# Bidirectional chunked scans in a hybrid encoder: cumulated sums spread over the partitions by transfers from a scratch in memory, four head buffers, and every head's two directions added on GpSimd

## The chip, the cores and the metric

The kernel runs on one core of one Trainium2 chip, in one launch. The metric is the device time in microseconds, the median of the runs. TensorE, VectorE, ScalarE and GpSimd run their own instruction streams and wait for each other on semaphores; SyncE (SP) issues the loads.

## The reference

Two layers work on x of 512 positions by 1024. Each layer normalizes x, projects it by one combined matrix, and feeds three mixers in parallel: dilated attention with 8 heads, a bidirectional state-space scan with 16 heads, and a short gated convolution. An output projection and a feed-forward part with a convolution follow. The change concerns the scan. Cut to what matters, for one direction:

```python
X = (xs * dt[..., None]).reshape(b, c, t, g, e, p)
a_cs = jnp.cumsum((dt * a).reshape(b, c, t, g, e), axis=2)
seg = a_cs[:, :, :, None] - a_cs[:, :, None, :]
decay = jnp.exp(jnp.where(lower, seg, -jnp.inf))
cb = jnp.einsum('bclgn,bcsgn->bclsg', Cc, Bc)
y_diag = jnp.einsum('bclsge,bcsgep->bclgep', cb[..., None] * decay, X)
...
y_off = jnp.einsum('bclgn,bcgepn->bclgep', Cc, s_in) * jnp.exp(a_cs)[..., None]
return (y_diag + y_off).reshape(b, s, h, p)
...
y = y_fwd + y_bwd + d_skip.astype(f32)[:, None] * xs
```

Positions are cut into four chunks of 128. For each head and direction the cumulated sum `a_cs` is needed twice over: once with the position along the free axis on all 128 partitions (to subtract the column of the other position), once as exp(a_cs) on the 64 partitions of the head's channels.

## The kernel before

All activations lie transposed, channels or features on the partitions and the 512 positions along the free axis. Every weight matrix comes in chunks of 128 x 1024. SP loads a chunk into one of two raw buffers (`load`, L307); ScalarE rounds it to the high part (`w_high`, L453); VectorE or GpSimd subtracts that from the raw chunk to get the low part (`low_after`, L747 on VectorE; `w_low`, L360 on GpSimd); TensorE then runs one tile, 8 blocks of three matmuls high x high, high x low, low x high with 512 columns each (L1080 to L1082). The high part of chunk n+2 is made once tile n is done, the load of chunk n+2 is issued once the low part of chunk n is made.

The order of the work is written out by hand for each engine. After the attention come 28 **slots**, one weight chunk each: 12 of the short convolution (`sc`), 8 of the gate z (`z`), 8 of the first half of the output projection (`o1`). The scan is laid into these slots, in two groups of 8 heads:

```python
SLOTS = CHUNKS[POS["sc", 0]:POS["o2", 0]]
GROUP_AT = (2, 14)
ROWS_AT = {GROUP_AT[h // 8] + 3 + h % 8: h for h in range(SSD_HEADS)}
PAIR_AT = {GROUP_AT[t // 4] + 5 + 2 * (t % 4): t for t in range(SSD_HEADS // 2)}
```

So heads 0 to 7 have slots 5 to 12, heads 8 to 15 slots 17 to 24, and pair t of heads 2t and 2t+1 has slots 7, 9, 11, 13, 19, 21, 23 and 25. In slots 0 to 26 the low weights are made on VectorE (L747).

What a head goes through:

- TensorE, in the middle of the head's tile (`row_sums`, L1241): two matmuls with a selector column spread over 128 columns put the head's cumulated sums, forward and backward, on all partitions in banks 2 and 3. The sums themselves are made once per layer (`cumulate`), copied to `CS` in a high and a low half.
- VectorE (`seg`): the **subtract** (L822) reads the banks and takes off the columns `AS`, for both directions in one instruction of 128 x 1024; the **clamp** (L825) follows.
- ScalarE: exp of the sums out of the banks into `EA` (L606), and the **matrix exp** of the head's buffer (L609).
- VectorE (`weigh`): the **multiply** by the masked products `CB` (L829).
- GpSimd, for even heads only (`add_directions`): the **add** of the two directions (L391).
- TensorE (`within`, L1255), at the end of the pair's slot: for each chunk the even head's sum, and the odd head's two directions one after the other, times `XT`. Before it `from_states` (L1268).
- VectorE (`combine`): L833 and L840 read PSUM, L841 adds; GpSimd (`add_backward`, L395) adds the backward part, later the gate z (`gate`, L400) and sums of squares (L373, L375).

A head's buffer (`head_e`) holds both directions, 4 KB per partition. There are three: two in `E` and one in `SQ`, taken in turn.

In a slot VectorE does, in this order: subtract and clamp of the slot's head; mask and state work of the group; what the slot's tile needs (`sc`: L968, L973, or L979 to L983; `o1`: L986); the multiply; the low weights; the combine of the slot's pair; the taps of the short convolution (L997) or the scaling of z (L1006); in slots 20 to 25 the low part of the scan's output (L739). GpSimd's order in a slot: the low part of the short convolution (L416), scaled states (L385), the add, `add_backward`, gates, sums of squares.

Of the kernel before, what the change touches and what calls it, by code (L numbers as in the profile page):

```python
# [10 lines left out]
P = 128  # L11
# [16 lines left out]
DIR = 32  # L28
# [106 lines left out]
def build_trunk(nc, a):  # L135
# [18 lines left out]
    def sem(name, per=0):  # L154
# [5 lines left out]
    SEL = sb("selectors", [P, 64], F32R)  # L160
# [35 lines left out]
                ("cs", 62, [P, SEQ], F32R), ("exp_cs", 64, [P, 2, 2, 384], F32), ("cb", 70, [P, 2, SEQ], F32),  # L196
# [12 lines left out]
    XT, SIN, BT, CS, EA, CB, E = (rm[n] for n in ("x_tok", "s_in", "b_tok", "cs", "exp_cs", "cb", "e"))  # L209
    HEAD_E = (E[:, 0, :, :], E[:, 1, :, :], SQ[:, :, :])  # L210
# [23 lines left out]
    sel_done, eps_done = sem("sel_done"), sem("eps_done")  # L234
# [35 lines left out]
    def head_e(h):  # L270

        return HEAD_E[h % 8 % 3]

# [13 lines left out]
    def _(sp):  # L287
# [67 lines left out]
    def _(pool):  # L355
# [33 lines left out]

# [14 lines left out]
        for layer in range(DEPTH):  # L404
# [7 lines left out]
            for s, (kind, i) in enumerate(SLOTS):  # L412
# [9 lines left out]
                if s in ROWS_AT and ROWS_AT[s] % 2 == 0:  # L422
# [25 lines left out]
    def _(act):  # L448
# [81 lines left out]
        for layer in range(DEPTH):  # L530
# [68 lines left out]
            for s, (kind, i) in enumerate(SLOTS):  # L599
                if s in ROWS_AT:  # L600
                    h = ROWS_AT[s]
                    half = slice(64 * (h % 2), 64 * (h % 2) + 64)
# [14 lines left out]
                if s == 0:  # L617
# [3 lines left out]
                    sc.activation(CS[0:64, :], BANK[0:64, 2, :], ACT.Copy).then_inc(cs_hi.handle, 1)  # L621
# [83 lines left out]
    def _(dve):  # L705
# [125 lines left out]
        def combine(t):  # L831
# [3 lines left out]
            dve.wait_ge(*ea_done.at(2 * t + 2))  # L835
# [13 lines left out]
        def state_in(n):  # L849
# [6 lines left out]
            if grp:  # L856
                dve.wait_ge(*t_read.at(4))
# [7 lines left out]
        for layer in range(DEPTH):  # L865
# [628 lines left out]
```

## Time and profile before

| | us |
|---|---|
| median of 3 runs | 1684.28 |
| lowest, highest | 1684.26, 1684.72 |
| the profiled execution's own time | 1684.64 |
| its span on the engines | 1682.9 |
| TensorE busy | 1659.0 |
| VectorE busy | 1001.9 |
| GpSimd busy | 687.4 |
| ScalarE busy | 679.8 |

The profile is one execution. The page gives each engine's busy time; other views list instructions by line, by time, or by stage. Matmuls are pipelined and their ends are modelled, so the length of one is read from the distance to the next. The two layers look alike; times quoted are those of the first, whose slots 0 to 27 lie from 223.7 to about 430 us.

### The profile page before, as it was taken

What the parts mean: (1) busy time and instruction counts of PE and PEld (TensorE: products, weight loads), DVE (VectorE), ACT (ScalarE), POOL (GpSimd) and SP (SyncE); (2) the same over time, 40 slices, a digit from 0 to 9 for tenths busy, and PEclk for the clock granted to TensorE, in tenths of its full rate; (3) what the DMA queues carried; (4) which work ended last, traced back from release to release, by engine and by line L of the source; (5) the groups of instructions that cost most, each with busy time, mean ns of one, the idle gap of its engine ahead of it and who ended that gap; (6) DMA issues with size and microseconds to landing.
All of it is one profiled execution on the core that took longest, in us unless ns stands there. A gap on an engine that the chain in (4) does not pass through costs nothing.

```text
span 1682.9 us, 20420 instructions
## 1 busy us (share of the span) xinstructions
PE 1659.0 (99%) x8004; PEld 1316.8 (78%) x8004; DVE 1001.9 (60%) x1387; ACT 679.8 (40%) x932; POOL 687.4 (41%) x339
## 2 busy tenths in 40 slices
PE   7999999999999999999999999999999999999999
PEld 5777787878778888888877777788777788888887
DVE  5589859778774545422236898596788654545100
ACT  5445553344443333332244555533543433333221
POOL 3432223233445555554443222232334455555443
PEclk9999999999999999999999999999999999999999
DMA  5532111212223232322224221112123223222233
GB/s 167 129 96 74 62 63 63 76 63 64 87 88 100 88 100 88 100 92 94 91 88 126 85 73 63 63 63 76 63 66 96 89 88 100 89 100 90 93 99 107
DMA packets 43231, 147.34 MB, mean 88 GB/s; under 512 B 5152, under 2 KB 5920, under 8 KB 43136
## 3 DMA queue, kind: packets, MB, share of 16 engines
q1 hardware_dynamic: 42752, 145.28, 26.9%
q0 software_dynamic: 384, 0.75, 0.4%
q8 instruction: 64, 1.05, 0.3%
q14 instruction: 31, 0.25, 0.1%
HBM read 143.17 MB, written 2.85 MB: 87 GB/s over the span
## 4 chain that ended last, share of the span: by engine, by line
PE 89%; DVE 6%; issue 2%; ACT 1%; POOL 1%; DMA 0%; SPq 0%; DVEq 0%
PE banks L1080 27%; PE banks L1082 26%; PE banks L1081 26%; PE banks L1172 2%; PE banks L1151 2%; PE banks L1160 2%; PE banks L1255 1%; DVE sb_w_lo L747 1%; PE banks L1268 1%; PE banks L1227 1%; PE banks L1131 1%; DVE sb_e L822 1%; PE banks L1241 1%; PE banks L1211 0%; DVE sb_squares L735 0%
## 5 line engine op out<-in xcount | busy, mean ns | idle before, releaser
L360 POOL TENSOR_TENSOR sb_w_lo<-sb_w_raw,sb_w_hi 128x1024 fp32r<-128x1024 f32 x202 | 490.4, 2428 | 633.1 <-ACT sb_w_hi L453 633.1
L1080 PE MATMUL banks<-sb_h_hi,sb_w_hi 128*128 128x512 f32 x1360 | 558.2, 410 | 16.1 <-POOL sb_w_lo L360 10.7
L453 ACT ACTIVATE sb_w_hi<-sb_w_raw 128x1024 fp32r<-128x1024 f32 x258 | 272.6, 1057 | 671.4 <-PE banks L1082 665.1
L1082 PE MATMUL banks<-sb_h_hi,sb_w_lo 128*128 128x512 f32 x1360 | 537.3, 395 | 0.0
L1081 PE MATMUL banks<-sb_h_lo,sb_w_hi 128*128 128x512 f32 x1360 | 537.1, 395 | 0.0
L1080 PEld LDWEIGHTS banks<-sb_h_hi,sb_w_hi 128*128 128x128 f32 x1360 | 256.5, 189 | 99.5 <-issue 36.9
L1081 PEld LDWEIGHTS banks<-sb_h_lo,sb_w_hi 128*128 128x128 f32 x1360 | 256.9, 189 | 61.8 <-issue 6.9
L1082 PEld LDWEIGHTS banks<-sb_h_hi,sb_w_lo 128*128 128x128 f32 x1360 | 256.5, 189 | 60.1
L1045 DVE TENSOR_TENSOR banks<-banks,sb_rstd 128x512 f32<-128x512 f32 x88 | 61.5, 699 | 144.0 <-PE banks L1082 135.7
L1080 PE MATMUL banks<-sb_ff_hi,sb_w_hi 128*128 128x512 f32 x352 | 138.9, 395 | 0.0
L1082 PE MATMUL banks<-sb_ff_hi,sb_w_lo 128*128 128x512 f32 x352 | 138.9, 395 | 0.0
L1081 PE MATMUL banks<-sb_ff_lo,sb_w_hi 128*128 128x512 f32 x352 | 138.9, 395 | 0.0
L1060 DVE TENSOR_TENSOR sb_x_stream<-banks,sb_x_stream 128x512 f32<-128x512 f32 x16 | 11.1, 692 | 199.3 <-PE banks L1082 199.3
L747 DVE TENSOR_TENSOR sb_w_lo<-sb_w_raw,sb_w_hi 128x1024 fp32r<-128x1024 f32 x56 | 76.1, 1359 | 23.5 <-ACT sb_w_hi L453 23.5
L606 ACT ACTIVATE sb_exp_cs<-banks 64x768 f32<-64x768 f32 x32 | 25.8, 808 | 139.8 <-DVE sb_e L822 109.0
L1080 PEld LDWEIGHTS banks<-sb_ff_hi,sb_w_hi 128*128 128x128 f32 x352 | 66.3, 188 | 15.6
L1082 PEld LDWEIGHTS banks<-sb_ff_hi,sb_w_lo 128*128 128x128 f32 x352 | 66.3, 188 | 15.5
L1081 PEld LDWEIGHTS banks<-sb_ff_lo,sb_w_hi 128*128 128x128 f32 x352 | 66.3, 188 | 15.4
L443 POOL TENSOR_TENSOR sb_ff_lo<-sb_ff_prod,sb_ff_hi 128x512 fp32r<-128x512 f32 x44 | 57.1, 1297 | 51.4 <-DVE sb_ff_hi L1056 51.4
L770 DVE SCALAR_TENSOR_TENSOR sb_xc<-banks,sb_params,sb_xc 128x509 f32<-128x509 f32 (+2 forms) x96 | 71.9, 748 | 4.5 <-ACT sb_xc L510 1.7
L516 ACT ACTIVATE sb_probs<-sb_scores,sb_neg_max 128x512 f32<-128x512 f32 x64 | 45.7, 716 | 57.2 <-DVE sb_neg_max L796 57.2
L1047 DVE SCALAR_TENSOR_TENSOR sb_ff_val<-banks,sb_params,sb_ff_val 128x511 f32<-128x511 f32 x44 | 33.0, 750 | 46.2 <-ACT sb_ff_val L686 46.2
(199 smaller groups left out, 2326.9 us busy)
## 6 DMA issues: line engine op xcount, KB each, us to landing
sb_w_raw<-w_in SPq DMA_DIRECT2D x88, 512.0 KB, 3.4
sb_w_raw<-w_up SPq DMA_DIRECT2D x88, 512.0 KB, 3.3
sb_w_raw<-w_out SPq DMA_DIRECT2D x32, 512.0 KB, 3.4
sb_w_raw<-w_down SPq DMA_DIRECT2D x32, 512.0 KB, 3.3
sb_bias_t<-bias_rows SPq DMA_DIRECT2D x16, 448.0 KB, 6.0
sb_w_raw<-w_down SPq DMA_DIRECT2D x16, 384.0 KB, 3.0
sb_x_stream<-x_t SPq DMA_DIRECT2D x4, 512.0 KB, 6.7
out_t<-sb_x_stream SPq DMA_DIRECT2D x8, 256.0 KB, 3.5
```

Source lines behind the costliest of these rows:

```text
L360: g.tensor_tensor(WLO[:, n % 2, :], W[:, n % 2, :], WHI[:, n % 2, :].bitcast(F32), ALU.subtract).then_inc(w_lo.handle, 1)
L443: g.tensor_tensor(FLO[:, t, :], FP[:, :], FHI[:, t, :].bitcast(F32), ALU.subtract).then_inc(ff_lo.handle, 1)
L453: sc.activation(WHI[:, n % 2, :], W[:, n % 2, :], ACT.Copy).then_inc(w_hi.handle, 1)
L516: sc.activation(PR[:, u % 4, :], S[:, u % 2, :], ACT.Exp, bias=NEGMAX[:, u % 4:u % 4 + 1], scale=-1.0, accum_out=DEN[:, u % 4:u % 4 + 1]). ...
L747: v.tensor_tensor(WLO[:, n % 2, :], W[:, n % 2, :], WHI[:, n % 2, :].bitcast(F32), ALU.subtract).then_inc(w_lo.handle, 1)
L770: ins = v.scalar_tensor_tensor(acc[:, lo:hi], src[:, lo + o:hi + o], par(PA_CONV7 + 8 * n + t), acc[:, lo:hi], ALU.mult, ALU.add)
L1045: v.tensor_tensor(bank(b), bank(b), RSTD, ALU.mult).then_inc(up_scaled.handle, 1)
L1080: mm(out, whi, hhi, start=start, stop=False)
L1081: mm(out, whi, hlo, start=False, stop=False)
L1082: return mm(out, wlo, hhi, start=False, stop=stop)
L1151: ins = mm(bank(2 + u % 2), qs[hs, h // 2, P * qt:P * qt + P], ks[hs, h // 2, :], start=n == 0, stop=n == 2)
L1160: ins = transpose(BANK[:, 4 + u % 2, P * j:P * j + P], PR[:, u % 4, P * j:P * j + P], con["ident"])
```

## The change

- The two selector matmuls per head, the selectors and the high and low halves of the sums go. Once per layer SP stores the 64 rows of sums (from `T`, as ScalarE copied them for the transposes) and their exps (`ER`, one exp on ScalarE in place of the copy of the high half) in a scratch in memory, `sum_rows`.
- For each head a transfer reads the head's two rows for all 128 partitions straight into its buffer (`head_rows`); for each pair two transfers bring the exps into `EA` (`pair_exps`). Both are issued by SP, between weight loads. The subtract works in place in the buffer; ScalarE's exp of the sums goes.
- There are four buffers, the fourth in two pieces of one region (`spread`), and buffer h % 4 is a head's. SP waits for the readers of a buffer before it fills it.
- GpSimd adds the two directions for odd heads too, and `within` has two matmul calls per chunk in place of three; it waits for the odd head's add.

The core of the diff:

```diff
+    sum_rows = nc.dram_tensor("sum_rows", [2, 2 * DIR, SEQ], F32).ap()
...
-        return HEAD_E[h % 8 % 3]
+        return HEAD_E[h % 4]
...
+        def store_rows():
+            sp.wait_ge(*cs_row.at(1))
+            sp.dma_start(sum_rows[0, :, :], T[0:2 * DIR, 0, :]).then_inc(rows_stored.handle, 16)
+            sp.wait_ge(*cs_exp.at(1))
+            sp.dma_start(sum_rows[1, :, :], ER[0:2 * DIR, :]).then_inc(rows_stored.handle, 16)
+
+        def head_rows(h):
+            grp, n = h // 8, h % 8
+            if h == 0:
+                sp.wait_ge(*rows_stored.at(32))
+                sp.wait_ge(*at_pv.at(UNITS))
+            if n % 4 == 2:
+                sp.wait_ge(*st_mm.at(6 * grp + 6))
+            if h == 3:
+                sp.wait_ge(*cb_mm.at(1))
+            if h >= 4:
+                sp.wait_ge(*y_mm.at(2 * ((h - 4) // 2) + 2))
+            rows = bass.AP(sum_rows.tensor, h * SEQ, [[0, P], [DIR * SEQ, 2], [1, SEQ]])
+            sp.dma_start(head_e(h), rows).then_inc(rows_landed[h % 4].handle, 16)
+
+        def pair_exps(t):
+            if t >= 2:
+                sp.wait_ge(*y_read.at(t - 1))
+            for d in range(2):
+                rows = bass.AP(sum_rows.tensor, (2 * DIR + DIR * d + 2 * t) * SEQ + (P, 0)[d], [[SEQ, 2], [0, 64], [1, SEQ - P]])
+                sp.dma_start(EA[:, t % 2, d, :], rows).then_inc(ea_landed[t % 2].handle, 16)
...
+                slot = pos - POS["sc", 0]
+                if slot == 4:
+                    store_rows()
+                if slot - 2 in ROWS_AT:
+                    head_rows(ROWS_AT[slot - 2])
+                if slot - 1 in PAIR_AT:
+                    pair_exps(PAIR_AT[slot - 1])
...
-                if s in ROWS_AT and ROWS_AT[s] % 2 == 0:
+                if s in ROWS_AT:
                     add_directions(ROWS_AT[s])
...
-                    act.wait_ge(*seg_read.at(h + 1))
-                    if h >= 4:
-                        act.wait_ge(*y_read.at(h // 2 - 1))
-                    sc.activation(EA[half, (h // 2) % 2, :, :].rearrange("p d l -> p (d l)"),
-                                  BANK[half, 2:4, :].rearrange("p b s -> p (b s)")[:, P:P + 768], ACT.Exp).then_inc(ea_done.handle, 1)
                     act.wait_ge(*seg_done.at(h + 1))
...
         def seg(h):
-            dve.wait_ge(*ab_mm.at(h + 1))
...
+            dve.wait_ge(*rows_landed[h % 4].at(16 * (h // 4 + 1)))
...
             v.tensor_tensor(head_e(h).rearrange("p d (c l) -> p d c l", l=P),
-                            BANK[:, 2:4, :].rearrange("p d (c l) -> p d c l", l=P), columns, ALU.subtract).then_inc(seg_read.handle, 1)
+                            head_e(h).rearrange("p d (c l) -> p d c l", l=P), columns, ALU.subtract).then_inc(seg_read.handle, 1)
...
-            pe.wait_ge(*gs_done.at(t + 1))
-            pe.wait_ge(*g_done.at(2 * t + 2))
+            pe.wait_ge(*gs_done.at(2 * t + 2))
...
             for c in range(QT):
-                for h, d in ((2 * t, 0), (2 * t + 1, 0), (2 * t + 1, 1)):
+                for h in (2 * t, 2 * t + 1):
...
-                             head_e(h)[:, d, P * c:P * c + P], start=d == 0, stop=d == h % 2)
+                             head_e(h)[:, 0, P * c:P * c + P], start=True, stop=True)
```

What it moves on VectorE, in slots 9 and 10 (heads 4 and 5) and the start of slot 11; `sb_e` and `sb_squares` are head buffers, `banks` is PSUM. Before:

```order
L822 TENSOR_TENSOR sb_e<-banks,sb_small 128x1024
L825 TENSOR_SCALAR sb_e<-sb_e 128x1024
L968 TENSOR_TENSOR sb_sc_c<-banks,sb_rstd 128x512
L829 TENSOR_TENSOR sb_e<-sb_e,sb_cb 128x1024
L747 TENSOR_TENSOR sb_w_lo<-sb_w_raw,sb_w_hi 128x1024
L833 SCALAR_TENSOR_TENSOR sb_xc<-sb_xc,sb_params,banks 128x512
L840 TENSOR_TENSOR sb_t_normed<-banks,sb_exp_cs 128x384 x2
L841 TENSOR_TENSOR sb_xc<-sb_xc,sb_t_normed 128x384
L822 TENSOR_TENSOR sb_squares<-banks,sb_small 128x1024
```

Now, the same stretch, and slot 10 to its end:

```order
L847 TENSOR_TENSOR sb_e<-sb_e,sb_small 128x1024
L850 TENSOR_SCALAR sb_e<-sb_e 128x1024
L990 TENSOR_TENSOR sb_sc_c<-banks,sb_rstd 128x512
L854 TENSOR_TENSOR sb_e<-sb_e,sb_cb 128x1024
L779 TENSOR_TENSOR sb_w_lo<-sb_w_raw,sb_w_hi 128x1024
L858 SCALAR_TENSOR_TENSOR sb_xc<-sb_xc,sb_params,banks 128x512
L865 TENSOR_TENSOR sb_t_normed<-banks,sb_exp_cs 128x384 x2
L866 TENSOR_TENSOR sb_xc<-sb_xc,sb_t_normed 128x384
L847 TENSOR_TENSOR sb_e<-sb_e,sb_small 128x1024
L850 TENSOR_SCALAR sb_e<-sb_e 128x1024
L995 TENSOR_TENSOR sb_sc_cx<-banks,sb_sc_c 128x512
L854 TENSOR_TENSOR sb_e<-sb_e,sb_cb 128x1024
```

The number and order of VectorE's instructions stay; the subtract no longer reads PSUM but the buffer that it writes.

On GpSimd, from the scaled states of the first group to pair 1 (`sb_e`, `sb_squares` and `sb_spread` are head buffers, L391 and L431 the add). Before:

```order
L416 TENSOR_TENSOR sb_ml_sc<-sb_sc_prod,sb_mh_sc 128x512
L391 TENSOR_TENSOR sb_e<-sb_e 128x512
L391 TENSOR_TENSOR sb_squares<-sb_squares 128x512
L395 TENSOR_TENSOR sb_xc<-sb_xc,sb_t_normed 128x384
L416 TENSOR_TENSOR sb_ml_sc<-sb_sc_prod,sb_mh_sc 128x512
L391 TENSOR_TENSOR sb_e<-sb_e 128x512
L395 TENSOR_TENSOR sb_xc<-sb_xc,sb_t_normed 128x384
```

Now:

```order
L456 TENSOR_TENSOR sb_ml_sc<-sb_sc_prod,sb_mh_sc 128x512
L431 TENSOR_TENSOR sb_e<-sb_e 128x512 x2
L431 TENSOR_TENSOR sb_squares<-sb_squares 128x512
L435 TENSOR_TENSOR sb_xc<-sb_xc,sb_t_normed 128x384
L456 TENSOR_TENSOR sb_ml_sc<-sb_sc_prod,sb_mh_sc 128x512
L431 TENSOR_TENSOR sb_spread<-sb_spread 128x512
L431 TENSOR_TENSOR sb_e<-sb_e 128x512
L435 TENSOR_TENSOR sb_xc<-sb_xc,sb_t_normed 128x384
```

One add more per odd head: of head 1 between those of heads 0 and 2, of head 3 after the second L456.

## Rows read from the trace of the kernel before

**Rows 1.** The page, busy us, share of the span and instructions of each engine.

```profile
PE 1659.0 (99%) x8004; PEld 1316.8 (78%) x8004; DVE 1001.9 (60%) x1387; ACT 679.8 (40%) x932; POOL 687.4 (41%) x339
```

**Rows 2.** The page, the chain that ended last, share of the span by engine.

```profile
PE 89%; DVE 6%; issue 2%; ACT 1%; POOL 1%; DMA 0%; SPq 0%; DVEq 0%
```

**Rows 3.** Stages: us, busy (instructions) of PE, PEld, DVE, ACT, POOL; PEclk, DMA share, GB/s.

```profile
252.80:317.50 64.70, 63.82 (x335) 51.69 (x334) 60.39 (x70) 23.20 (x26) 21.39 (x12) 1.00 0.20 66
346.50:417.80 71.30, 70.02 (x382) 56.97 (x380) 60.08 (x67) 34.28 (x38) 29.45 (x18) 1.00 0.19 60
317.50:346.50 29.00, 29.00 (x156) 23.29 (x155) 14.50 (x19) 10.52 (x13) 5.18 (x6) 1.00 0.22 73
```

**Rows 4.** VectorE in order of time, slots 8 to 10: start, us, instruction, idle before.

```profile
287.02 1.22 DVE L829 TENSOR_TENSOR sb_e<-sb_e,sb_cb 128x1024 f32<-128x1024 f32 x1
288.16 2.32 DVE L747 TENSOR_TENSOR sb_w_lo<-sb_w_raw,sb_w_hi 128x1024 fp32r<-128x1024 f32 x1
290.40 1.21 DVE L822 TENSOR_TENSOR sb_e<-banks,sb_small 128x1024 f32<-128x1024 f32 x1
...
293.46 1.23 DVE L829 TENSOR_TENSOR sb_e<-sb_e,sb_cb 128x1024 f32<-128x1024 f32 x1 [0.52 <-ACT sb_e L609]
294.60 1.22 DVE L747 TENSOR_TENSOR sb_w_lo<-sb_w_raw,sb_w_hi 128x1024 fp32r<-128x1024 f32 x1
295.74 0.74 DVE L833 SCALAR_TENSOR_TENSOR sb_xc<-sb_xc,sb_params,banks 128x512 f32<-128x512 f32 x1
296.51 1.15 DVE L840 TENSOR_TENSOR sb_t_normed<-banks,sb_exp_cs 128x384 f32<-128x384 f32 x2
...
298.18 1.22 DVE L822 TENSOR_TENSOR sb_squares<-banks,sb_small 128x1024 f32<-128x1024 f32 x1
...
301.35 1.22 DVE L829 TENSOR_TENSOR sb_squares<-sb_squares,sb_cb 128x1024 f32<-128x1024 f32 x1 [0.63 <-ACT sb_squares L609]
```

**Rows 5.** GpSimd in order of time, the same slots.

```profile
287.19 2.21 POOL L416 TENSOR_TENSOR sb_ml_sc<-sb_sc_prod,sb_mh_sc 128x512 fp32r<-128x512 f32 x1 [4.41 <-DVE sb_mh_sc L983]
294.77 2.21 POOL L391 TENSOR_TENSOR sb_e<-sb_e 128x512 f32<-128x512 f32 x1 [5.38 <-DVE sb_e L829]
298.34 1.02 POOL L395 TENSOR_TENSOR sb_xc<-sb_xc,sb_t_normed 128x384 f32<-128x384 f32 x1 [1.36 <-DVE sb_xc L841]
```

**Rows 6.** TensorE in order of time, the selector matmuls of one head and what follows.

```profile
295.94 0.62 PE L1241 MATMUL banks<-sb_cs,sb_selectors 128*128 128x512 f32 x2
296.39 0.39 PE L1080 MATMUL banks<-sb_h_hi,sb_w_hi 128*128 128x512 f32 x1
```

**Rows 7.** The chain in order of time: `within` of pair 3, start, us.

```profile
321.77 1.90 PE banks L1255 x24
```

**Rows 8.** Groups by line: busy us, mean ns, idle before and releaser.

```profile
L391 POOL TENSOR_TENSOR sb_e<-sb_e 128x512 f32<-128x512 f32 x12 | 26.8, 2232 | 53.6 <-DVE sb_e L829 53.6
L391 POOL TENSOR_TENSOR sb_squares<-sb_squares 128x512 f32<-128x512 f32 x4 | 8.8, 2209 | 31.6 <-DVE sb_squares L829 31.6
L606 ACT ACTIVATE sb_exp_cs<-banks 64x768 f32<-64x768 f32 x32 | 25.8, 808 | 139.8 <-DVE sb_e L822 109.0
```

**Rows 9.** VectorE in order of time, multiply and low weights of slot 12.

```profile
317.84 1.23 DVE L829 TENSOR_TENSOR sb_e<-sb_e,sb_cb 128x1024 f32<-128x1024 f32 x1 [1.23 <-ACT sb_e L609]
318.98 1.22 DVE L747 TENSOR_TENSOR sb_w_lo<-sb_w_raw,sb_w_hi 128x1024 fp32r<-128x1024 f32 x1
```

**Rows 10.** In order of time, slots 24 and 25: VectorE, GpSimd, TensorE.

```profile
409.73 2.62 DVE L825 TENSOR_SCALAR sb_e<-sb_e 128x1024 f32<-128x1024 f32 x1
413.47 2.35 DVE L829 TENSOR_TENSOR sb_e<-sb_e,sb_cb 128x1024 f32<-128x1024 f32 x1 [0.53 <-ACT sb_e L609]
...
409.40 2.40 POOL L373 TENSOR_TENSOR sb_sq_ssd<-sb_sq_ssd 128x1024 f32<-128x1024 f32 x1
...
413.47 1.27 POOL L400 TENSOR_TENSOR sb_xc<-sb_xc,sb_z 128x512 f32<-128x512 f32 x1
...
415.93 1.97 PE L1255 MATMUL banks<-sb_e,sb_x_tok 128*64 128x128 f32 x24 [0.78 <-issue]
```

**Rows 11.** The page, DMA issues: KB each, median us from issue to landing.

```profile
sb_w_raw<-w_in SPq DMA_DIRECT2D x88, 512.0 KB, 3.4
...
sb_bias_t<-bias_rows SPq DMA_DIRECT2D x16, 448.0 KB, 6.0
```

**Rows 12.** TensorE in order of time, its first matmul, its twelfth and the next.

```profile
10.73 0.76 PE L1080 MATMUL banks<-sb_h_hi,sb_w_hi 128*128 128x512 f32 x1 [10.73 <-POOL sb_w_lo L360]
...
15.55 0.39 PE L1082 MATMUL banks<-sb_h_hi,sb_w_lo 128*128 128x512 f32 x1
15.78 0.39 PE L1080 MATMUL banks<-sb_h_hi,sb_w_hi 128*128 128x512 f32 x1
```

More of the change, by code:

```diff
@@ L159, in build_trunk @@
     con = {n: CON[:, i, :] for i, n in enumerate(CONSTS)}
-    SEL = sb("selectors", [P, 64], F32R)
     PAR = sb("params", [P, DEPTH, PA_N])
@@ L195, in build_trunk @@
                 ("x_tok", 40, [P, QT, 512], F32), ("s_in", 48, [P, 2, 3, SEQ], F32), ("b_tok", 60, [P, QT, P], F32),
-                ("cs", 62, [P, SEQ], F32R), ("exp_cs", 64, [P, 2, 2, 384], F32), ("cb", 70, [P, 2, SEQ], F32),
+                ("exp_rows", 62, [P, SEQ], F32), ("spread", 32, [P, 16, SEQ], F32), ("exp_cs", 64, [P, 2, 2, 384], F32), ("cb", 70, [P, 2, SEQ], F32),
                 ("e", 74, [P, 2, 2, SEQ], F32), ("mh_sc", 82, [P, 4, SEQ], F32R), ("ml_sc", 90, [P, 4, SEQ], F32R),
@@ L208, in build_trunk @@
     QHI, QLO, KHI, KLO = (rm[n] for n in ("q_high", "q_low", "k_high", "k_low"))
-    XT, SIN, BT, CS, EA, CB, E = (rm[n] for n in ("x_tok", "s_in", "b_tok", "cs", "exp_cs", "cb", "e"))
-    HEAD_E = (E[:, 0, :, :], E[:, 1, :, :], SQ[:, :, :])
+    XT, SIN, BT, ER, EA, CB, E = (rm[n] for n in ("x_tok", "s_in", "b_tok", "exp_rows", "exp_cs", "cb", "e"))
+    HEAD_E = (E[:, 0, :, :], E[:, 1, :, :], SQ[:, :, :], rm["spread"][:, 0:16:15, :])
     SCC, CX, SCA, SCP, Z = (rm[n] for n in ("sc_c", "sc_cx", "sc_acc", "sc_prod", "z"))
@@ L233, in build_trunk @@
     x_stored = sem("x_stored")
-    sel_done, eps_done = sem("sel_done"), sem("eps_done")
+    eps_done = sem("eps_done")
+    rows_stored = sem("rows_stored", 32)
+    rows_landed = [sem(f"rows_landed{i}", 64) for i in range(4)]
+    ea_landed = [sem("ea_landed0", 128), sem("ea_landed1", 128)]
     bias_mm, bias_row = sem("bias_mm"), sem("bias_row")
@@ L945, in _ @@
                     at_low(3)
-                    dve.wait_ge(*cs_hi.at(1))
-                    v.tensor_tensor(CS[64:128, :], BANK[0:64, 2, :], CS[0:64, :].bitcast(F32), ALU.subtract).then_inc(cs_lo.handle, 1)
                     dve.wait_ge(*dec_exp.at(1))
@@ L1103, in block_of, with tile @@
                 ins.then_inc(w_used.handle, 1)
-        def tile(kind, i, width=P, head=None):
+        def tile(kind, i, width=P):
             for k in range(KT):
-                if k == KT // 2 and head is not None:
-                    row_sums(head)
                 block_of(kind, i, k, width)
@@ L1227, in chunk_state @@
             mm(bank(4 + d), BT[:, c, :], SQ[:, j % 2, :], start=True, stop=True).then_inc(st_mm.handle, 1)
-        def row_sums(h):
-            if h:
-                pe.wait_ge(*ea_done.at(h))
-                pe.wait_ge(*seg_read.at(h))
-            else:
-                pe.wait_ge(*cs_lo.at(1))
-                pe.wait_ge(*cs_col.at(1))
-            if h % 8 == 0:
-                pe.wait_ge(*tok_copied.at(5 * (h // 8) + 1))
-            if h == 0:
-                pe.wait_ge(sel_done.handle, 1)
-            for d in range(2):
-                ins = mm(bank(2 + d), SEL[:, column(d, h):column(d, h) + 1].to_broadcast([P, P]), CS[:, :], start=True, stop=True)
-            ins.then_inc(ab_mm.handle, 1)
         def within(t):
-            pe.wait_ge(*gs_done.at(t + 1))
-            pe.wait_ge(*g_done.at(2 * t + 2))
+            pe.wait_ge(*gs_done.at(2 * t + 2))
             if t % 4 == 0:
@@ L1270, in from_states, with output_first @@
             ins.then_inc(yo_mm.handle, 1)
-        def output_first(m, head):
+        def output_first(m):
             s, b = weights("o1", m), tile_bank("o1", m)
             for k in range(KT):
-                if k == KT // 2 and head is not None:
-                    row_sums(head)
                 at = slice(P * k, P * k + P)
@@ L1345, in _ @@
                 if kind == "o1":
-                    output_first(i, ROWS_AT.get(s))
+                    output_first(i)
                 else:
-                    tile(kind, i, head=ROWS_AT.get(s))
+                    tile(kind, i)
                 if s == 0:
```

32 lines of the change are left out of this document (9 added, 23 removed).

## The prediction

> **What bounds the kernel now.** I read the page first, then the chain, then busy time by stage, then the engines' rows in the scan stage. On the page TensorE is busy for 99% of the span and VectorE for 60% [rows 1], and the chain that ended last lies to 89% on TensorE [rows 2]. So for most of the span the time is TensorE's count of matmuls. The table by stage shows where that isn't the whole story [rows 3]: in slots 5 to 12 (252.8 to 317.5) VectorE is busy for 60.39 of 64.70 us, in slots 17 to 25 (346.5 to 417.8) for 60.08 of 71.30, and in the stretch between them for 14.50 of 29.00. VectorE's idle time in slots 5 to 12 is the 0.5 to 0.6 us per head in which it waits for ScalarE's exp [rows 4]. Otherwise its instructions stand back to back, so in these slots VectorE sets the pace as much as TensorE does.
>
> VectorE and GpSimd hold each other up [rows 4, 5]. The low weights (L747) take 1.22 us alone, and 2.32 where a GpSimd subtraction (L416) had been waiting since 287.19: that one ran from the end of the multiply (288.24), and VectorE stood for 1.10 us. A GpSimd add (L391) that starts at 294.77 ends at 296.98, 1.16 after the low weights end at 295.82: it stands behind them, then runs for 1.16. The combine step after it reads PSUM (L833, L840) and isn't slowed. L395 took 1.02 beside the subtract from PSUM (L822 at 298.18, 1.22), and neither waited. So two instructions of these engines exclude each other if VectorE takes all of its data from SBUF; the one that waits runs next, before the other engine's next one.
>
> **TensorE's part of the change.** Two matmuls per head go: the pair at 295.94 holds the next tile until 296.39, 0.45 us [rows 6]. 32 heads give 14.4. `within` falls from 24 records to 16 per pair of heads: 1.90 us a pair [rows 7], a third of it is 0.63, 16 pairs give 10.1. Together 24.5 us, 12.2 per layer. It counts only where TensorE doesn't wait.
>
> **VectorE's part.** The number of its instructions per head is the same, but the subtract now takes both inputs from SBUF. I take its time alone as that of the multiply of the same shape, 1.22 against 1.21 to 1.22 from PSUM [rows 4], so zero. What is new is that it, and the clamp after it, can be blocked. GpSimd gets 16 more adds, one per odd head, to the 16 that it has, at 2.2 us each with their wait [rows 8]. In even-head slots the add runs under the combine step; in odd-head slots no combine follows, and the next VectorE instruction has its data in SBUF. Slots 5 to 12, against the times of the trace:
> - add 0 blocks the subtract of head 1, add 1 that of head 2, add 3 that of head 4, add 5 the short-convolution tap of slot 10: 4 x 1.10 = 4.4. (Add 0 is there now, but beside a subtract from PSUM.)
> - L395 of pairs 1 and 2 waits behind the subtracts of heads 5 and 7 and then blocks their clamps: 2 x 0.95 = 1.9.
> - ScalarE's exp of the sums (L606, 0.81 us [rows 8]) is gone, which let the matrix exp start some 0.12 late in three of these slots: -0.4.
>
> The multiply of head 7, which ends at 319.07 [rows 9], so ends 5.9 later. `within` of pair 3 used to need this alone, and found it ready 2.7 us before its start at 321.77 [rows 7]. Now it needs add 7, behind the low weights: 319.07 + 5.9 + 1.14 + 1.16 = 327.3, 5.5 late; its own matmuls are 0.63 shorter, so slot 14 starts 4.9 late. TensorE has no idle time in the stretch that follows (29.00 of 29.00 busy [rows 3]), so nothing is caught up: VectorE idles there and TensorE doesn't.
>
> Slots 17 to 25, the same way, with the shift left out: a gate product (L400, 1.27 alone [rows 10]) before the subtract of head 8, 0.5; add 8 before that of head 9, 0.6; gates 2 and 3 before clamp and multiply of head 9, 0.8 more than now; add 9 before head 10, 0.5; L395 before head 11, 0.4: 2.8 in all. It passes through ScalarE's Silu of z, which comes after the exp of head 11, into the low weights of slot 20. Then add 13 blocks the low part of slot 22 (1.1), a gate the subtract of head 14 (1.2), L395 that of head 15 (0.95). In slot 24 the clamp already stands behind L373 (2.62 for 0.69) and the multiply behind a gate (2.35 for 1.23) [rows 10]; the gate now comes after add 15, which gives back 0.5. Sum 5.5: the multiply of head 15 ends at 415.82 + 5.5, add 15 another 2.3 later, at 423.6, where TensorE started `within` at 415.93 [rows 10]: 7.7 late, 7.1 after the 0.63. One layer costs 4.9 + 7.1 = 12.0, both 24.0.
>
> The subtract has never been seen blocked, since half of its data came from PSUM. The nearest row is the multiply, same shape, two inputs in SBUF: 2.35 behind a gate [rows 10]. I take it as blocked like that. If its second input, eight columns spread out, didn't count, only add 5 and add 13 would block: 0.7 in the first group, so TensorE is 0.3 late there, less 0.63; 1.1 in the second, 3.3 late, less 0.63; 2.4 per layer, 1689. That end is kept for the range. The Trainium skill (SBUF — State Buffer, Who interferes with whom) says that a VectorE instruction with two SBUF inputs contends with a GpSimd one that reads SBUF, as an exclusive lock for the whole instruction, and that one with a single SBUF input doesn't. By that rule the subtract joins the blocked and the sum is the 24.0; without it, 4.8.
>
> **Transfers.** Per layer 16 of 512 KB to the head buffers, 16 of 192 KB for the exps, 2 stores of 128 KB, all on SP's queue between the weight loads. Waits on that queue: the buffer's readers (`within` of the pair that used it, two slots back) are done when the weight load ahead in the queue is released, so weight loads aren't held. A 512 KB load lands in 3.4 us, a broken-up one of 448 KB in 6.0 [rows 11]. The issue follows the low weights of two slots before: for head 5 at 290.48, and its subtract starts at 298.18 [rows 4], 7.7 us later and more once VectorE is late. 3.4 and 6.0 both fit, so zero; were they later, the price is the lateness at each head. They add 11.5 MB in some 165 us, 70 GB/s, to the 60 to 73 of these stretches [rows 3], where the DMA engines are busy to a fifth: covered. On VectorE the low half of the sums (L947) and the selectors in setup go, off the chain; on ScalarE one copy becomes an exp of the same size: zero.
>
> **The sum.** The profiled execution took 1684.64 us (span 1682.9); 1684.64 + 24.0 = 1708.6. It stands 0.36 above the median of the three runs, so against that **1708.3 us**. Own range 1689 to 1722: the lower end is the unblocked subtract, the upper one rival 3 and the 4.9 of slots 5 to 12 once more, for blocks that the order of before doesn't show.
>
> **Rivals.**
> 1. Not slower: VectorE isn't held up by what GpSimd gets. TensorE is late at pair 3 only if the new blocks come to more than about 1 us (2.7 of lead, less 2.3 for low weights and add, and 0.63 saved). With none, add 7 ends at 319.07 - 0.4 + 2.3 = 321.0 and slot 14 starts 1.4 early; add 15 ends at 418.1 and slot 26 starts 1.6 late: 0.2 per layer, 1684.7. For it: half of the adds run under the combine step now. Against it: the 2.32 and 2.35 [rows 4, 10]. Chance 0.13.
> 2. Faster: TensorE's 24.5 us come through, 1659.8. VectorE would have to do slots 5 to 12 in 59 us (64.70 less eight heads and three pairs), and it has 60.39 of work there [rows 3]. Chance 0.05.
> 3. Slower still, by the clock. TensorE's first matmuls, after 10.73 us of idling, start 0.44 us apart (eleven in 4.82 us), later ones 0.23 [rows 12], the lower and the upper level of 1.2 and 2.4 GHz; in the stages of the scan the granted clock is 1.00 [rows 3]. Eleven at the lower level cost 2.3. My stalls of 3 to 6 us before pairs 3 and 7 are longer than any inside the program now. If each starts the engine at the lower level, 4 x 2.3 = 9.2 more: 1717.5. No row shows a start after a stall of that size. The Trainium skill (TensorE: Matmul & The Clock Gate, Part 1) has the clock halved after idling and back after sustained work; by it this rival holds. Chance 0.17.
> 4. Slower, by transfers: 256 pieces of 2 KB out of the same two rows land later than 8 us. At 12 us about half of the heads come 2 us late, 16 x 2 = 32: 1740. Against it 3.4 and 6.0 [rows 11]. Chance 0.08.
>
> **How the numbers follow.** Forecast 0.57, and the rivals 0.13, 0.05, 0.17, 0.08. Faster or slower by 0.2% is 3.4 us, about what a measurement of this kernel tells from no change. Rival 2 is faster; rival 1 is the same; the others are slower: 0.05, 0.13, 0.82. The range 1682 to 1722 holds rival 1, rival 3 and nearly all of the forecast, and leaves out rivals 2 and 4 and some of the tails.
>
> **What the profile after would show.** Right: the subtract's mean near 1.7 us, in odd or following slots 2.3; GpSimd's adds twice as many at 2.2; TensorE waiting for these adds before `within`, 3 to 6 us at pairs 3 and 7; the stretch between the groups as long as now; the rest of the layers unchanged. Wrong: subtracts at 1.22 beside adds (rival 1); waits of VectorE on the rows' transfers (rival 4); matmuls 0.43 apart behind the stalls (rival 3).

## The result, and the profile after

The changed kernel takes 1710.64 us (median; 1710.08 to 1712.36), the kernel before 1684.30 beside it: ratio 1.0158, 95% interval 1.0140 to 1.0175, 26.3 us slower. The forecast was 1708.3. The profiled execution after has a span of 1708.3, 25.4 more than before.

The page after, the part with busy times, answers to [rows 1]:

```profile
span 1708.3 us, 20013 instructions
## 1 busy us (share of the span) xinstructions
PE 1648.0 (96%) x7812; PEld 1302.5 (76%) x7812; DVE 1017.5 (60%) x1384; ACT 654.7 (38%) x900; POOL 730.9 (43%) x355
```

TensorE issues 192 instructions fewer and is busy for 11.0 us less, though the span grew: it waits. Its waits in the first layer's scan (us in total, times, longest):

```profile
PE banks L1257 <- POOL sb_spread L431: 10.8, 3, 4.3
PE banks L1102 <- DVE sb_w_lo L779: 4.8, 4, 1.9
PE banks L1257 <- POOL sb_e L431: 4.3, 3, 3.2
PE banks L1102 <- DVE sb_z L1028: 1.6, 1, 1.6
PE banks L1142 <- POOL sb_sq_ssd L416: 0.8, 1, 0.8
```

`within` (now L1257) waits for GpSimd's adds (now L431), 15.1 us in one layer, where before it waited 0.8 in all. The longest of these waits are 4.28 us before pair 1, 3.21 before pair 6, 4.10 before pair 7 and 2.43 before pair 3. Some of VectorE's instructions around slots 8 to 10, which answer to [rows 4]:

```profile
289.94 2.28 DVE L779 TENSOR_TENSOR sb_w_lo<-sb_w_raw,sb_w_hi 128x1024 fp32r<-128x1024 f32 x1
292.15 2.28 DVE L847 TENSOR_TENSOR sb_e<-sb_e,sb_small 128x1024 f32<-128x1024 f32 x1
...
300.99 1.22 DVE L847 TENSOR_TENSOR sb_e<-sb_e,sb_small 128x1024 f32<-128x1024 f32 x1
302.24 1.39 DVE L850 TENSOR_SCALAR sb_e<-sb_e 128x1024 f32<-128x1024 f32 x1
...
307.04 2.56 DVE L1019 SCALAR_TENSOR_TENSOR sb_sc_acc<-sb_sc_cx,sb_params,sb_sc_acc 128x511 f32<-128x511 f32 x2
309.96 1.23 DVE L847 TENSOR_TENSOR sb_squares<-sb_squares,sb_small 128x1024 f32<-128x1024 f32 x1 [0.35 <-DVE sb_sc_acc L1019]
```

and GpSimd's beside them, which answer to [rows 5]:

```profile
288.97 2.17 POOL L456 TENSOR_TENSOR sb_ml_sc<-sb_sc_prod,sb_mh_sc 128x512 fp32r<-128x512 f32 x1 [4.41 <-DVE sb_mh_sc L1005]
291.10 2.24 POOL L431 TENSOR_TENSOR sb_spread<-sb_spread 128x512 f32<-128x512 f32 x1
...
301.15 1.93 POOL L435 TENSOR_TENSOR sb_xc<-sb_xc,sb_t_normed 128x384 f32<-128x384 f32 x1 [1.36 <-DVE sb_xc L866]
306.07 2.20 POOL L431 TENSOR_TENSOR sb_e<-sb_e 128x512 f32<-128x512 f32 x1 [2.98 <-DVE sb_e L854]
```

Add 3 waits behind the low weights and runs until 293.34; the subtract of head 4 stands behind it, 2.28 us where head 5's takes 1.22. Add 5 stretches the two taps of slot 10 to 2.56 (1.53 before), L435 the clamp of head 5 to 1.39 (0.69 alone). The subtracts of heads 1 and 2 took 2.30 and 2.29. These are the blocks that the prediction named.

How late TensorE is, from the first matmul of a stage in the first layer (before, then after):

```profile
329.28 0.60 PE L1207 MATMUL banks<-sb_constants,sb_bc 128*128 128x128 f32 x4
423.51 1.02 PE L1122 MATMUL banks<-sb_sq_ssd,sb_constants 128*128 128x512 f32 x2
```

```profile
333.46 0.60 PE L1225 MATMUL banks<-sb_constants,sb_bc 128*128 128x128 f32 x4
435.31 1.02 PE L1142 MATMUL banks<-sb_sq_ssd,sb_constants 128*128 128x512 f32 x2
```

Slots up to 14 cost 4.2, the rest 7.6 more: 11.8 in the first layer, and 13.6 of the 25.4 fall in the second. The 7.6 aren't VectorE's alone. `within` of pair 7, after a wait of 4.10 us:

```profile
426.37 0.48 PE L1257 MATMUL banks<-sb_squares,sb_x_tok 128*64 128x128 f32 x1 [4.10 <-POOL sb_spread L431]
...
428.28 0.80 PE L1102 MATMUL banks<-sb_mh_at,sb_w_hi 128*128 128x512 f32 x1
428.87 0.63 PE L1103 MATMUL banks<-sb_ml_at,sb_w_hi 128*128 128x512 f32 x1
429.30 0.63 PE L1104 MATMUL banks<-sb_mh_at,sb_w_lo 128*128 128x512 f32 x1
...
431.34 0.39 PE L1103 MATMUL banks<-sb_ml_at,sb_w_hi 128*128 128x512 f32 x1
```

The matmuls stand 0.43 apart, the lower of the two levels [rows 12]; the granted clock from 424.4 to 431.2 is 0.50. The 16 short ones take 1.91 us up to the next tile; after pair 3, where TensorE had waited 2.43 and the clock stayed up, they took 1.02 (326.75 to 327.77). With seven long ones at 0.2 each, the lower clock costs 0.9 + 1.4 = 2.3 here; the second layer shows the same, and 1.5 more in slot 14 (granted clock 0.66 from 1171 to 1176). The clock also fell in six other places of the two scans, behind stalls of 1.8 to 4.3 us, for instance behind the 4.28 before pair 1 of the first layer (0.50 from 291.3 to 298.1). Behind each of these six TensorE waits again for VectorE or an add, so the sum above leaves them out; what they cost by themselves isn't shown.

One thing the forecast had at zero shows too. Transfers issued in a stretch of 16 us around slot 8 (count, KB each, median us to landing):

```profile
sb_spread<-sum_rows SPq DMA_DIRECT2D x1, 512.0 KB, 5.9
sb_w_raw<-w_in SPq DMA_DIRECT2D x1, 512.0 KB, 9.8
sb_e<-sum_rows SPq DMA_DIRECT2D x1, 512.0 KB, 10.7
sb_exp_cs<-sum_rows SPq DMA_DIRECT2D x2, 192.0 KB
```

A weight load of 9.8 us, where [rows 11] has 3.4. What is issued while both exps transfers of a pair are under way is late. In the changed kernel VectorE waits for rows for 2.1 us in all, so this looked small. The page's chain that ended last, which answers to [rows 2], gives it more weight:

```profile
PE 80%; DVE 9%; DMA 3%; issue 3%; POOL 2%; ACT 2%; SPq 0%; DVEq 0%; POOLq 0%; ACTq 0%
```

The 3% are the rows of one buffer (`sb_squares`, heads 2, 6, 10 and 14), some 50 us of transfers in the path that set the end, where DMA had 0% before. Neither the 2.1 us nor the 3% is the price: that took the experiments below.

### The profile page after: what moved, and what is told of

Its sections match the earlier page's. It is cut to its first block, busy times and chain, and to the rows that moved or that the text cites. A ratio compares the mean times of both kernels' runs of the same rounds, so it can differ in the third digit from the quotient of the medians.

```text
span 1708.3 us, 20013 instructions
## 1 busy us (share of the span) xinstructions
PE 1648.0 (96%) x7812; PEld 1302.5 (76%) x7812; DVE 1017.5 (60%) x1384; ACT 654.7 (38%) x900; POOL 730.9 (43%) x355
## 3 DMA queue, kind: packets, MB, share of 16 engines
q8 instruction: 62, 1.02, 0.3%
## 4 chain that ended last, share of the span: by engine, by line
PE 80%; DVE 9%; DMA 3%; issue 3%; POOL 2%; ACT 2%; SPq 0%; DVEq 0%; POOLq 0%; ACTq 0%
PE banks L1102 24%; PE banks L1104 23%; PE banks L1103 23%; DMA sb_squares<-sum_rows 3%; DVE sb_w_lo L779 2%; PE banks L1192 2%; PE banks L1171 2%; PE banks L1180 2%; DVE sb_e L847 1%; PE banks L1151 1%; PE banks L1245 1%; POOL sb_sq_ssd L414 1%; DVE sb_squares L847 1%; DMA sb_w_raw<-w_in 1%; DVE sb_t_normed L865 1%
## 5 line engine op out<-in xcount | busy, mean ns | idle before, releaser
L431 POOL TENSOR_TENSOR sb_e<-sb_e 128x512 f32<-128x512 f32 x16 | 35.3, 2204 | 59.6 <-DVE sb_e L854 59.6
```

What stands on the lines that cost most here:

```text
L431: g.tensor_tensor(head_e(h)[:, 0, :], head_e(h)[:, 0, :], head_e(h)[:, 1, :], ALU.add).then_inc(gs_done.handle, 1)
```

## The experiments

The theory: VectorE is held by GpSimd where the subtract has both inputs in SBUF, TensorE waits for VectorE and the adds. Rivals: the transfers; the longer wait of `within` alone; the clock.

**One half of the change at a time.** Odd heads' adds back on TensorE:

```diff
-                if s in ROWS_AT:
+                if s in ROWS_AT and ROWS_AT[s] % 2 == 0:
                     add_directions(ROWS_AT[s])
...
-                for h in (2 * t, 2 * t + 1):
+                for h, d in ((2 * t, 0), (2 * t + 1, 0), (2 * t + 1, 1)):
...
```

> The changed kernel with the odd heads' adds taken back: GpSimd adds the even heads only, and within runs three matmuls per chunk again and waits for the odd head's multiply, not for its add. The transfers, the four buffers and the subtract from SBUF stay. By the exclusion theory the blocks of adds 1, 3 and 5 go (subtracts of heads 2 and 4, tap of slot 10: 3.1 us), so the multiply of head 7 is 2.3 late where it was 5.4, and within of pair 3, which needs nothing more, starts about when it did before the change; pair 7 is about 2.5 late, with no stall over 2 us and no drop of the clock: 2 x 2.2 = 4.4 above before, 1688.7 (1684 to 1693). If the transfers were the cause, they are all still there: 1705 or more, with VectorE waiting for rows. If only the longer wait of within counted (add behind the low weights, 2.3 us at pairs 3 and 7) and the blocked subtracts did not, it would be 1684 less the saved selectors, 1680 or below.

1701.59 us (ratio to the kernel before, measured beside it, 1.0105, 95% interval 1.0090 to 1.0120; so for all that follow): 13 above what the theory gave, past its range, and nearer to the figure for the transfers. VectorE waits 8.0 us for rows here.

The kernel before with all heads' adds on GpSimd and two matmuls per chunk, selectors kept (the reverse edit of the two lines above, on that kernel):

> The kernel before with one part of the change alone: GpSimd adds the directions of all heads, and within has two matmuls per chunk and waits for the odd head's add. The selector products, the exp of the sums and the subtract from PSUM stay. By the exclusion theory the subtract runs beside the new adds (1.22 us in every head), and only the tap of slot 10 (1.0) and the low part of slot 22 (1.1) are blocked anew. Pair 3 is then held by add 7 alone, and slot 14 starts 0.1 later than before; pair 7 waits for add 15: 2.2 late, or 4.4 if the clock drops behind the stall. 1684.3 + 2 x (2.3 to 4.5) = 1689 to 1693. If the longer wait of within were the cause by itself and the move of the subtract to SBUF counted for nothing, it would stand near the changed kernel, 1705 to 1711.

1686.12 (1.0009, 1.0000 to 1.0019): the 16 added adds and the longer wait of `within`, less the third of its matmuls that goes, cost 1.7, below the range, and all its subtracts take 1.21 to 1.23. So the longer wait alone isn't the cause.

**The subtract's second input.** In the changed kernel, the columns in PSUM:

```diff
-    AS = SM[:, 0, :].rearrange("p (c n) -> p c n", n=64)
...
+    AS = BANK[:, 3, 256:512].rearrange("p (c n) -> p c n", n=64)
```

> The changed kernel with the 64 columns per chunk that the subtract takes off kept in PSUM (bank 3, columns 256 to 511) in place of SBUF: the same instructions, but the subtract has one input in SBUF and one in PSUM again. All adds, all transfers and the wait of within stay. By the exclusion theory no subtract is blocked: all 32 at 1.22, the adds beside them at 1.1 to 1.2. The blocks of the changed kernel's subtracts are 3.2 us in slots 5 to 12 and 3.5 in slots 17 to 25; so the scan loses 1.2 and 2.0 per layer, and up to 2.2 more where the clock still drops before slot 26: 1684.3 + 6.4 to 10.8, about 1692 (1687 to 1698). If the subtract was slow for another reason (a strided second operand, data that a transfer has just written), or if the wait of within is the cause, nothing moves: 1709 to 1712, and subtracts at 1.6 to 2.3.

1698.78 (1.0088, 1.0071 to 1.0104), 11.9 faster than the changed kernel, 0.8 past the range. Add 0 and the subtract of head 1, GpSimd's row and then VectorE's:

```profile
266.34 2.27 POOL L432 TENSOR_TENSOR sb_e<-sb_e 128x512 f32<-128x512 f32 x1
```

```profile
267.38 1.21 DVE L848 TENSOR_TENSOR sb_e<-sb_e,banks 128x1024 f32<-128x1024 f32 x1
```

The add stands behind the low weights until 267.47 and then runs side by side with the subtract. In the changed kernel the same subtract, beside the same add, took

```profile
267.65 2.30 DVE L847 TENSOR_TENSOR sb_e<-sb_e,sb_small 128x1024 f32<-128x1024 f32 x1
```

All 32 subtracts take 1.21 to 1.22 with the columns in PSUM. So it is the inputs' place that decides. The Trainium skill (SBUF — State Buffer, Who interferes with whom) has an exclusive lock for two SBUF inputs against a GpSimd instruction that reads SBUF; the trace agrees, 2.30 against 1.21. The same section of the Trainium skill frees an instruction with one SBUF input only outside VectorE's 2-port modes, a condition that the prediction left out. The clamp, with one input, is blocked in these traces (1.39 for 0.69); they don't name its mode.

Both edits together:

> Both of those edits on the changed kernel: odd heads' adds back on TensorE, and the subtract's columns in PSUM. By the exclusion theory only the clamps of heads 5 and 7, the low weights beside the sc part's subtraction, and gates stay blocked. The multiply of head 7 is 5.4 - 3.2 - 1.0 = 1.2 later than before the change, 1.4 before the point where within of pair 3 used to start, and TensorE is there earlier by the selectors' 3.6: slot 14 starts 1.4 earlier; slots 17 to 25 lose 0.5. Per layer -0.9: 1682.5 (1679 to 1687), the same as before within what can be told. If the transfers cost anything, it stands above 1690. If TensorE's count of matmuls set the end, its saving of 14.4 would come through: 1670.

1700.69 (1.0094, 1.0079 to 1.0109). The exclusion at the subtract and the odd adds are gone, and 18 us of what the theory gave didn't come. VectorE's wait for rows over the whole span, and the transfers of slots 5 to 12:

```profile
DVE sb_squares L849 <- DMA sb_squares<-sum_rows: 14.5, 8, 3.5
```

```profile
sb_w_raw<-w_in SPq DMA_DIRECT2D x10, 512.0 KB, 4.0
sb_e<-sum_rows SPq DMA_DIRECT2D x3, 512.0 KB, 6.8
sb_exp_cs<-sum_rows SPq DMA_DIRECT2D x8, 192.0 KB
sb_squares<-sum_rows SPq DMA_DIRECT2D x2, 512.0 KB, 8.5
```

VectorE waits 14.5 us for the rows of heads 2, 6, 10 and 14. The theory, as the only cost, fell here; a second one had been covered. In the trace of the changed kernel the stretch 286 to 288.5 shows what holds the queue: a DMA share of 0.19 from 286 to 288 and 0.13 from 288 to 290, and nearly nothing but small pieces,

```profile
DMA packets 87, 0.14 MB, mean 55 GB/s; under 512 B 10, under 2 KB 81, under 8 KB 86
```

the exps' 1.5 KB pieces: two to three of 16 engines' worth of work.

**The exps by halves.** Four transfers per pair in place of two, so that the outer dimension is 64 and not 2:

```diff
             for d in range(2):
-                rows = bass.AP(sum_rows.tensor, (2 * DIR + DIR * d + 2 * t) * SEQ + (P, 0)[d], [[SEQ, 2], [0, 64], [1, SEQ - P]])
-                sp.dma_start(EA[:, t % 2, d, :], rows).then_inc(ea_landed[t % 2].handle, 16)
+                for half in range(2):
+                    rows = bass.AP(sum_rows.tensor, (2 * DIR + DIR * d + 2 * t + half) * SEQ + (P, 0)[d], [[0, 64], [1, SEQ - P]])
+                    sp.dma_start(EA[64 * half:64 * half + 64, t % 2, d, :], rows).then_inc(ea_landed[t % 2].handle, 16)
```

> The previous experiment (odd adds on TensorE, subtract's columns in PSUM), with the exps of the sums sent by four transfers per pair, one for each direction and each half of 64 partitions, in place of two over 2 x 64 partitions: the same bytes and the same number of pieces. The theory that the trace suggested after the first experiments: the 256 pieces of 1.5 KB of a pair trickle through two of the 16 DMA engines, one behind the other, for some 9 to 10 us, and what is issued behind them (a weight load, the rows of heads 2, 6, 10 and 14) lands 9.5 to 11 us after its issue where others take 3.8 and 5.7. By halves, the outer dimension of a transfer is 64 and the pieces lie on all engines: weight loads at 3.4 to 4.5 throughout, rows at 5 to 6, no wait of VectorE for rows, and what was expected of the previous experiment holds: 1682.5 (1679 to 1687). If the pieces are slow because of their size or because they read one row 64 times, nothing changes: 1699 to 1702, or more by the extra issues.

1682.06 (0.9987, 0.9978 to 0.9997), as expected; VectorE waits for no row, and the same part of the view reads

```profile
sb_w_raw<-w_in SPq DMA_DIRECT2D x11, 512.0 KB, 3.4
sb_e<-sum_rows SPq DMA_DIRECT2D x3, 512.0 KB, 5.7
sb_exp_cs<-sum_rows SPq DMA_DIRECT2D x16, 96.0 KB, 4.9
sb_squares<-sum_rows SPq DMA_DIRECT2D x2, 512.0 KB, 5.2
```

Same bytes, same pieces. The Trainium skill (DMA: Bandwidth & Descriptors, Why a DMA increments its semaphore by 16 and not by 1) lets a transfer use the largest number of engines up to 16 that divides the slowest dimension of both its source and its destination: two for the exps, 16 by halves. The traces agree: a pair's 256 pieces, 65 ns each, take 8.3 to 10.0 us in the changed kernel, with two under way at a time on the mean and never more than four; by halves they take 2.4 to 4.0 us, with five to ten under way, among other transfers.

> The changed kernel with the subtract's columns in PSUM and the exps by halves; GpSimd keeps all 32 adds. If the two costs of the change are the exclusion at the subtract and the two slow transfers, both are gone, and what is left is what the added adds cost alone (1.7 us, by the experiment with the selectors kept) plus blocked clamps (0.7 each, four per layer): 1687 (1683 to 1691). If the odd adds have a price of their own, the wait of within behind them with stalls of over 3 us and a drop of the clock, it stands at 1692 to 1698.

1686.40 (1.0011, 1.0001 to 1.0020), as expected: transfers and all adds on GpSimd, without the block at the subtract, come out 2.0 above the kernel before.

> The changed kernel with the exps by halves alone: subtract from SBUF, all adds, as it was. The two costs overlap: while VectorE is held by the exclusion, the rows have time to land, and the trace of the changed kernel shows VectorE waiting for rows for only 2.1 us in four places. So the transfers are no longer late (3.8 and 5.7 us) and the time hardly moves: 1708 (1705 to 1711). If the slow transfers were the main cost in the changed kernel too, it falls to 1695 or below.

1710.58 (1.0154, 1.0139 to 1.0169): nothing gained, inside the range. VectorE now waits for no row, and TensorE waits about as long as in the changed kernel. That the rows have time while VectorE is held fits this.

> The first experiment (odd heads' adds on TensorE, subtract with both inputs in SBUF) with the exps by halves, so that no transfer is late: the fourth corner of the square of odd adds (GpSimd or TensorE) and columns (SBUF or PSUM). By the exclusion theory the even heads' adds, gates and backward adds still block subtracts: add 0 that of head 1 (1.1), and in slots 17 to 25 some 2.5 us; so 3.6 per layer above the kernel with the columns in PSUM (1682.1): 1689 (1685 to 1692), as the first experiment was expected to come out before the slow transfers were seen. If the odd adds alone made the loss, it stands at 1682 to 1683; if the subtract's inputs alone did, near 1705 to 1710.

1691.56 (1.0044, 1.0029 to 1.0059), inside the range. The square, in us, with the slow exps and by halves:

| | columns in SBUF | columns in PSUM |
|---|---|---|
| odd adds on GpSimd, slow exps | 1710.64 | 1698.78 |
| odd adds on TensorE, slow exps | 1701.59 | 1700.69 |
| odd adds on GpSimd, by halves | 1710.58 | 1686.40 |
| odd adds on TensorE, by halves | 1691.56 | 1682.06 |

By halves the odd adds cost 4.3 with the columns in PSUM and 19.0 in SBUF; the SBUF columns cost 9.5 without the odd adds and 24.2 with them. Of the 28.5 between the opposite corners, 14.7, about half, come only where both are there, as the blocks of subtracts 2 and 4 by adds 1 and 3 do. The slow exps cost 18.6 with neither of the two, 10.0 and 12.4 with one, and 0.1 in the changed kernel.

**The clock.** Extra matmuls ahead of the waits of pairs 1, 3, 6 and 7 in the changed kernel (3, 2, 2, 3; nobody reads the results):

```diff
+            if t == 1:
+                pe.wait_ge(*cs_col.at(1))
+            for _ in range({1: 3, 3: 2, 6: 2, 7: 3}.get(t, 0)):
+                mm(bank(3), con["ident"], CON[:, 0:4, :].rearrange("p a b -> p (a b)"), start=True, stop=True)
             pe.wait_ge(*gs_done.at(2 * t + 2))
```

> The changed kernel with 3, 2, 2 and 3 extra matmuls (128 x 128 by 128 x 512, constants by constants, fp32, into the unused bank 3, about 1 us each) ahead of the wait of within for pairs 1, 3, 6 and 7: TensorE works in most of the stalls of 2.1 to 4.3 us, and nobody reads the results. The matmuls that now stand 0.43 us apart behind the stalls should stand 0.23 apart. By the ledger of the two traces the lower clock costs 1.5 us before slot 14 of the second layer and 2.2 before slot 26 of both: 1710.6 - 5.9 = 1704.7 (1703 to 1707). If the lower clock is hidden in the waits of VectorE, nothing moves: 1709 to 1712.

1707.13 (1.0133, 1.0118 to 1.0149), 0.1 past the range: 3.5 of the 5.9, and 2.2 to 6.8 between single runs of the two kernels. The granted clock rose from 0.988 to 0.995, not to 1.00; the drop in slot 14 of the second layer is gone, those behind pair 7 are shorter. So the clock has its share, some 3.5 by this run; the 5.9 stay an estimate, the sum of what matmuls lost at the lower level in the two traces.

**A version that beats both.** From the kernel of 1682.06: the rounding copy of the short convolution to ScalarE, then also the sum of squares behind the multiply of head 15. The first edit puts ScalarE's copy after the matrix exp of the slot:

```diff
-                    dve.wait_ge(*evac[b].at(n + 1))
-                    v.tensor_copy(rm["mh_sc"][:, t, :], SCP[:, :]).then_inc(sc_hi.handle, 1)
...
+                if kind == "sc" and i % 3 == 2:
+                    b, n = TILE_BANK[kind, i]
+                    act.wait_ge(*evac[b].at(n + 1))
+                    sc.activation(rm["mh_sc"][:, i // 3, :], SCP[:, :], ACT.Copy).then_inc(sc_hi.handle, 1)
```

> The fastest kernel so far (odd adds on TensorE, columns in PSUM, exps by halves) with the rounding copy of the gated short convolution (0.43 us in slots 2, 5, 8 and 11) moved from VectorE to ScalarE. If VectorE still sets the pace in slots 5 to 12, the multiply of head 7 ends about 0.9 earlier per layer: 1680.5 (1679 to 1682). If TensorE does by now, nothing moves: 1681.5 to 1682.5.

1678.04 (0.9966, 0.9954 to 0.9977), more than expected and below the range. Part of it goes with the clock: the three runs with a granted clock of 1.000 took 1676.8 to 1677.4, the two with 0.998 1680.2 and 1680.5, and without the edit it was 0.996 to 0.999. The second edit, on GpSimd:

```diff
+                if s == 24:
+                    pool.wait_ge(*g_done.at(SSD_HEADS))
+                    sum_squares(0)
                 if s in (20, 22, 24):
                     gate(s // 2 - 6)
...
-                if s == 23:
-                    sum_squares(0)
```

> The same, and GpSimd's sum of squares of the first group, which ran from slot 23 on, waits for the multiply of head 15, with the gate of slot 24 behind it. In the trace of the fastest kernel so far that sum and that gate block the clamp of head 15 (2.62 us for 0.69) and its multiply (2.32 for 1.22), 3.0 us, and within of pair 7, which needs this multiply, waits 2.8 us. By the exclusion theory clamp and multiply go back to 0.69 and 1.22 and the wait and the drop of the clock behind it go: 2.5 to 4 us per layer, 1675 (1672 to 1678). If the sum of squares is then late for the matmul behind slot 26, 1680 or above.

1671.44 (0.9925, 0.9910 to 0.9940): below the range, and 12.9 us faster than the kernel before. The clamp and the multiply of head 15 stand at their own length, where the kernel without this edit had 2.62 and 2.32:

```profile
405.54 0.69 DVE L858 TENSOR_SCALAR sb_spread<-sb_spread 128x1024 f32<-128x1024 f32 x1
...
407.37 1.23 DVE L862 TENSOR_TENSOR sb_spread<-sb_spread,sb_cb 128x1024 f32<-128x1024 f32 x1 [0.53 <-ACT sb_spread L647]
```

> The kernel before, with the selectors and all else as it was, and the same two edits of order as the last experiment: the rounding copy on ScalarE, the sum of squares and the gate of slot 24 behind the multiply of head 15. TensorE sets the end there in nearly all slots: it waits 0.8 us ahead of within of pair 7 and 0.9 for low weights of slot 7 in each layer. If what the last experiment gained comes from the transfers in place of the selectors, this one can gain those waits at most: 1682.5 (1680.5 to 1684.3). If the gain is that of the two edits by themselves, it falls to 1674 or so, as far below the kernel before as the last one was below the fastest of before it (10 us).

1681.58 (0.9983, 0.9973 to 0.9993), inside the range: the same two edits give the kernel before 2.9. So 10 of the 12.9 come from the transfers in place of the selectors, once VectorE keeps up. That it is TensorE's share of them fits the 14.4 us of selector matmuls, but ScalarE's exp of the sums went with these, and no run parts the two.

## Why the prediction came out

- **What bounds the kernel**: right. The 24.5 us that TensorE was to save brought nothing, because VectorE and the adds behind it set the pace; with VectorE relieved, the transfers bring 10.
- **The subtract, with both inputs in SBUF, is blocked**: right, and shown: in the same kernel with the columns in PSUM it isn't. With the exps by halves, the columns in SBUF cost 24.2 us beside all adds and 9.5 without the odd ones.
- **The sizes**: 4.9 in slots 5 to 12 was 4.2; a clamp lost 0.70, not 0.95. In slots 17 to 25 the multiply of head 15 was 4.1 late (8.24, less the shift of 4.18), not 5.5: the term for the blocks there was 1.4 too large. That multiply takes 1.23 again, which gives back 1.1 where the sum had 0.5, and heads 10 and 14 wait 0.4 and 0.5 for rows, which the sum did not have. The lower clock, which the forecast had at zero, put 2.3 back: 7.6 against 7.1.
- **The waits**: the sum goes by the last pair of each group, and these waited as named, though pair 3 with 2.43 less than the 3 to 6. The waits of 4.28 before pair 1 and 3.21 before pair 6 weren't foreseen.
- **Rival 3** was half right. Behind the stall of 4.1 us before pair 7 the clock fell in both layers, at 2.3 each as priced; at pair 3 (2.43 us) only in the second, at 1.5. So about 6 came by the traces, not 9.2, and the extra matmuls got 3.5 back. The forecast and this rival weren't alternatives: both happened.
- **Transfers at zero**: this step was wrong. "3.4 and 6.0 both fit" held for the rows where nothing slow stood ahead (5.7 and 5.9), but the exps got no time at all, and with an outer dimension of 2 they held the queue for some 10 us per pair; weight loads were held too (9.8). Rival 4 had the effect and blamed the wrong transfers (the rows, not the exps). The time didn't show it, since the blocks covered it: with the slow exps left in, moving the columns brought 11.9 us where it brings 24.2, and both edits together 10.0 where they bring 28.5.
- **Rival 1** would have needed the subtract unblocked, which only the columns in PSUM gave, and the exps mended: 1686.40 where it said 1684.7.

The total, 2.3 us off, is closer than its parts, and that is luck: the blocks came out some 4 us smaller over both layers, the lower clock that the forecast had at zero put some 6 back, and the slow transfers were covered.

## What to carry to other kernels

When an operand moves from PSUM to SBUF, look at what GpSimd runs beside every instruction that now has all its inputs in SBUF: the price isn't in the instruction's own time. A cost that a profile shows as small may be covered by the one beside it, so take them away together as well as one by one. And give a replicating transfer an outer dimension that all the DMA engines can share.

## What the runs showed of the hardware

- A clamp, with its one input and its output in SBUF, is blocked by GpSimd too: 1.39 beside L435, 2.62 beside the sum of squares, 0.69 alone, where the subtract of the same shape takes 1.21.
- Two stalls of the same 2.43 us before pair 3 left TensorE's clock up in one layer and were followed by the lower level in the other, in slot 14. Ahead of it the first layer had stalls of 1.8, 4.3 and 1.0 us in slots 7, 9 and 13, the second of 1.8, 3.2 and 1.5. The stall of 1.78 in slot 7, alike in both layers, was followed by the lower level in the second alone (granted clock 0.66 from 1113 to 1118).
- Two transfers of 192 KB with two pieces under way at a time on the mean delayed the 512 KB behind them by 6 us (9.8 against 3.8); the same bytes in four transfers, with five to ten pieces under way on the mean, landed in 4.9 us, and the loads and rows beside them in 3.4 and 5.2 to 5.8.
